# Turning the attention output from token rows to channel rows: from eight PE transpositions to sixteen DVE block transpositions per layer

## The chip, the cores and the metric

The kernel runs on one core of one Trainium2 chip. The metric is the device time of one execution in microseconds (us). A core has a matrix engine (PE, with its weight loads shown as PEld), a vector engine (DVE), an activation engine (ACT), a general engine (POOL) and a queue that issues the weight transfers (SP). Each engine runs its own list of instructions in order; they meet at semaphores.

## What is computed

Two layers of a decoder trunk over 256 tokens with 1024 channels. Each layer is: a gated feed-forward block, a token-mixing block, and a second gated feed-forward block. In the mixing block one projection `w_in` gives the queries, keys and values of four heads, three inputs of a short convolution and two sets of 1024 gate channels. The part that the change touches is this one:

```python
attn = diff_attention(q1, q2, k1, k2, vh, rel_bias, lam)
attn = rmsnorm(attn, subln_g[l], SUBLN_EPS) * (1.0 - lambda_init)
y_attn = attn.reshape(B, T, ATTN_W) @ w_branch_attn[l]
y_conv = (c_b * causal_depthwise_conv(c_c * c_u, conv_w[l])) @ w_branch_conv[l]
merged = jax.nn.sigmoid(g_attn) * y_attn + jax.nn.sigmoid(g_conv) * y_conv
x = x + merged @ w_out[l]
```

## The kernel before, in words

Activations lie with channels on the 128 partitions and tokens along the row, so that a matrix product takes a 128x128 piece of a weight as the stationary operand and 256 tokens as the moving one. The attention output comes out the other way, with tokens on the partitions (`attn`: head, token half, 128 channels), and must be turned before it meets `w_branch_attn`.

Every float32 product is made of three: the weight and the activation are each split into a rounded part and a remainder. Weights come in **units** of four 128x256 pieces (512 KB). For a unit, SP loads `raw`, ACT rounds it to `w_hi` (`hi()`, L502), DVE subtracts to get `w_lo` (`lo()`, L818), and PE runs 16 matmuls in four steps of two wide ones with `w_hi` (L1232, or L1236 in halves) and two narrow ones with `w_lo` (L1241). There are four slots of each buffer. A slot's `raw` is loaded again once DVE has made the `lo` of the unit four before; `hi()` waits for its load and until PE has used the unit four before. ACT and DVE prepare about three units ahead of PE. Two units make a set of accumulator banks; ACT copies one half out (`copy_acc`, L514) and DVE adds the other half (`sum_acc`, L830) and scales the sum (`gate_pair` by way of `scaled`, L893).

The order on each engine is written out by hand. Behind the heads' loop stand twelve **gate units**, the last columns of `w_in`. During them ACT and DVE norm the attention output: ACT squares it (L721), DVE and ACT make the reciprocal root, and ACT scales the rows of `attn` (L744, `attn_scaled`). DVE meanwhile does the convolution's taps (L1115) and its last product (L1146). PE turns `attn` between gate unit 9 and gate unit 10 by eight transpositions into the banks `score` and `mixed` (L1406, `attn_turned`). ACT brings these back to `attn` with the norm's gain (L753) and rounds them into `mix` (L759, `attn_hi`); DVE makes the remainder (L1151, `mix_lo`). Gate units 10, 11 and 12 follow on PE, and then the **branch units**: units 1 and 2 multiply `mix`'s attention half and wait for the first `mix_lo`, units 3 and 4 its convolution half and wait for the second (L1157); a second round of four units follows, then the output projection. The DVE list in this stretch reads: last convolution product, `lo` of gate unit 12, `lo` of branch unit 1, `gate_pair` of gate units 9 and 10, the remainder of `mix`, `lo` of branch units 2 and 3, the convolution's remainder, `gate_pair` of gate units 11 and 12, `lo` of branch unit 4.

Of the kernel before, what the change touches and what calls it, by code (L numbers as in the profile page):

```python
# [25 lines left out]
F32 = mybir.dt.float32  # L26
F32R = mybir.dt.float32r
ACT = mybir.ActivationFunctionType
ALU = mybir.AluOpType
AX = mybir.AxisListType  # L30

P = 128
D_MODEL, SEQ, DEPTH = 1024, 256, 2
# [3 lines left out]
N_HEADS = ATTN_W // V_DIM  # L37
# [13 lines left out]
QT = SEQ // P  # L51
PAIR = 2
COLS = PAIR * P
UK = 4
RING = 4
LEAD = 3
# [36 lines left out]
P_MIX, P_FFN2, P_NEXT, P_CONV, P_SUBLN, P_LAM = 0, KT, 2 * KT, 3 * KT, 3 * KT + CONV_K * CONV_T, \  # L93
# [55 lines left out]
def wait(eng, *pairs):  # L149


    for _, value in pairs:
        if not isinstance(value, int):
            eng.compute_val(value)
    for sem, value in pairs:
        eng.wait_ge(sem, value)


def trunk(nc, x, norm_ffn1_g, ffn1_w_gate, ffn1_w_up, ffn1_w_down, norm_mix_g, w_in,
# [3 lines left out]
    with ExitStack() as ctx:  # L163
        def sb(name, shape, dt=F32):
            return ctx.enter_context(nc.sbuf_tensor(name, [P, *shape], dt))
# [16 lines left out]
        mix = hm[:, KT:2 * KT, :]  # L182

        proj = sb("proj", [3 * N_HEADS + 1, SEQ])
# [38 lines left out]
        prob_t = sb("prob_t", [KEYS])  # L223
        v_tok = sb("v_tok", [QT, V_DIM])
        attn = sb("attn", [N_HEADS, QT, V_DIM])
        attn_sq = sb("attn_sq", [N_HEADS * QT])
        attn_ms = sb("attn_ms", [N_HEADS * QT])
        attn_inv = sb("attn_inv", [N_HEADS * QT])
# [2 lines left out]
        ident = sb("ident", [P])  # L231
        mean_ones = sb("mean_ones", [P])
        pars = sb("pars", [DEPTH, PARS])
        cur = sb("cur", [PARS])
# [25 lines left out]
        side = [score[:, 0, :], score[:, 1, :], ps_c, ps_d]  # L260
# [220 lines left out]
        def _(act):  # L481
# [9 lines left out]
            layers = Count()  # L491
# [6 lines left out]
            def hi(tiles=UK):  # L498

                s = slot[0] % RING  # L500
                wait(act, (loaded[s], loads.now + 16), (used, split.now + 1))
                nc.scalar.copy(w_hi[:, s, 0:tiles, :], raw[:, s, 0:tiles, :]).then_inc(hi_split, 1)  # L502
                split.add()
                slot[0] += 1
                if slot[0] % RING == 0:
                    loads.add(16)
# [163 lines left out]
            for l in range(DEPTH):  # L670
# [77 lines left out]
                copy_acc(2)  # L748

                hi()  # L750
                wait(act, (attn_turned, layers.now))
                for b in range(2):
                    last = nc.scalar.activation(  # L753
                        attn[:, 2 * b:2 * b + 2].rearrange("p h t d -> p (h t d)"), side[b], ACT.Copy,
                        scale=cur[:, P_SUBLN:P_SUBLN + 1])
                last.then_inc(attn_gained, 1)
                hi()
                wait(act, (attn_gained, layers.now))
                nc.scalar.copy(mix[:, 0:N_HEADS, 0:SEQ],  # L759
                               attn[:, :, :, :].rearrange("p h t d -> p h (t d)")).then_inc(attn_hi, 1)  # L760
                copy_acc(2)
                hi()
                hi()
# [29 lines left out]
        def _(dve):  # L793
# [19 lines left out]
            def lo(tiles=UK):  # L813


                s = slot[0] % RING
                wait(dve, (hi_split, split.now + 1))
                nc.vector.tensor_tensor(w_lo[:, s, 0:tiles, :], raw[:, s, 0:tiles, :], w_hi[:, s, 0:tiles, :],  # L818
                                        ALU.subtract).then_inc(lo_split, 1)
                split.add()  # L820
                slot[0] += 1
# [224 lines left out]
            for l in range(DEPTH):  # L1046
# [60 lines left out]
                def gate_pair(i, j):  # L1107
                    t = (HEAD_ITERS + i) * 2 * PAIR + j * PAIR
                    scaled(late[:, t:t + PAIR, :], rstd)

                def taps(k):
                    d = CONV_K - 1 - k
                    for t in range(CONV_T):
                        tap = P_CONV + k * CONV_T + t
                        last = nc.vector.scalar_tensor_tensor(  # L1115
                            out=conv[:, t, d:], in0=conv_in[:, t, 0:SEQ - d], scalar=cur[:, tap:tap + 1],
                            in1=conv[:, t, d:], op0=ALU.mult, op1=ALU.add)
                    own(last)
# [25 lines left out]
                gate_pair(1, 1)  # L1144

                nc.vector.tensor_tensor(conv, conv, conv_b, ALU.mult).then_inc(conv_ready, 1)  # L1146
                lo()
                lo()
                gate_pair(2, 0)
                wait(dve, (attn_hi, layers.now))  # L1150
                nc.vector.tensor_tensor(mix[:, 0:N_HEADS, SEQ:2 * SEQ],  # L1151
                                        attn[:, :, :, :].rearrange("p h t d -> p h (t d)"),
                                        mix[:, 0:N_HEADS, 0:SEQ], ALU.subtract).then_inc(mix_lo, 1)
                lo()
                lo()
                wait(dve, (conv_hi, layers.now))
# [52 lines left out]
        def _(pe):  # L1209
# [139 lines left out]
            for l in range(DEPTH):  # L1349
                ffn()  # L1350
                normed_sets(QKV_ITERS)

                def first_unit():
                    multiply(new_set(), [xm[:, k, :] for k in range(UK)], True, False)

                def other_units():
                    multiply(acc[(sets.fixed - 1) % ACCS], [xm[:, k, :] for k in range(UK, KT)], False, True)
                    first_unit()  # L1360
                    multiply(acc[(sets.fixed - 1) % ACCS], [xm[:, k, :] for k in range(UK, KT)], False, True)

                first_unit()
                with loop(pe, HEAD_ITERS, {unit: 4, sets: 2, head: 1}):
                    head.add()


                    wait(pe, (head_copied, head.now + layers.now))
                    for sm in range(2):
                        half = slice(sm * HEAD_DIM, (sm + 1) * HEAD_DIM)  # L1370
                        nc.tensor.matmul(score[:, sm, 0:SEQ], head_qkv[half, 0, P:SEQ], head_qkv[half, 1, :],  # L1371
                                         start=True, stop=True)
                        mm = nc.tensor.matmul(score[:, sm, SEQ:KEYS], head_qkv[half, 0, 0:P],
                                              head_qkv[half, 1, 0:P], start=True, stop=True)
                    mm.then_inc(scored, 1)

                    wait(pe, (pv_read, head.now))
                    for t in range(QT):
                        mm = nc.tensor.transpose(v_ps[:, t * V_DIM:(t + 1) * V_DIM],  # L1379
                                                 head_qkv[:, 2, t * P:(t + 1) * P], ident[:, :])  # L1380
                    mm.then_inc(v_turned, 1)
                    other_units()
                    wait(pe, (prob_ready, head.now))
                    for b in range(KEYS // P):
                        mm = nc.tensor.transpose(prob_t_ps[:, b * P:(b + 1) * P], prob[:, b * P:(b + 1) * P],
                                                 ident[:, :])
                    mm.then_inc(prob_turned, 1)
                    first_unit()

                    wait(pe, (v_copied, head.now), (prob_copied, head.now))  # L1390
                    for k in range(QT):
                        nc.tensor.matmul(pv_ps[:, 1, :], prob_t[:, k * P:(k + 1) * P], v_tok[:, k, :],  # L1392
                                         start=(k == 0), stop=(k == QT - 1))
                    nc.tensor.matmul(pv_ps[:, 0, :], prob_t[:, SEQ:KEYS], v_tok[:, 0, :], start=True,
                                     stop=True).then_inc(pv_done, 1)

                with loop(pe, GATE_ITERS - 1, {unit: 4, sets: 2}):
                    other_units()
                    first_unit()

                layers.add()
                wait(pe, (attn_scaled, layers.now))
                for h in range(N_HEADS):
                    for t in range(QT):
                        col = ((h % 2) * QT + t) * P
                        mm = nc.tensor.transpose(side[h // 2][:, col:col + P], attn[:, h, t, :], ident[:, :])  # L1406
                mm.then_inc(attn_turned, 1)
                other_units()

                mixes.add(2)  # L1410
                with loop(pe, BRANCH_ITERS, {unit: 4, sets: 4}):
                    for n in range(2):
                        for j in range(2):
                            multiply(new_set(merge_sets[2 * n + j], len(merge_sets)), [mix[:, n * UK + k, :] for k in range(UK)], True, True,
                                     (mix_lo, mixes.now - 1 + n), halves=False)
                branch_pairs.add(XPAIRS)
                for i in range(OUT_ITERS):
                    two_sets(merged, merged_lo, branch_pairs, in_turn=i == 0, halves=False)
                pairs.add(XPAIRS)
                ffn(last=l == DEPTH - 1)  # L1420
# [24 lines left out]
```

## Time and profile before

| what | value |
|---|---|
| median of 3 runs | 1100.95 us (1100.9 to 1101.44) |
| profiled execution, its own time | 1100.44 us |
| span of the profiled execution | 1098.7 us |
| PE busy | 1082.2 us, 98% of the span, 6404 matmuls |
| DVE busy | 816.4 us, 74% |
| ACT busy | 635.7 us, 58% |
| mean granted TensorE clock | 0.995 of full speed |

The profiled execution has 1.7 us around its span. "Busy" is time in which an engine has an instruction in flight. A wait is put down to the engine whose semaphore came last. Times in the stretches below are microseconds from the start of the span. The two layers are 536.9 us apart in the stretch that matters, and the second repeats the first there to within some hundredths of a microsecond, so rows of the first layer stand for both.

### The profile page before, as it was taken

The page shows a single profiled execution, that of the slowest core. Times are in us where ns is not written, and L with a number is a line of the kernel's source. Part 1 is how long each engine was busy: PE and PEld are TensorE (multiplying, and loading weights), DVE is VectorE, ACT ScalarE, POOL GpSimd, SP SyncE. Part 2 cuts the span into 40 slices and gives each one's busy share as a digit, 9 for nine tenths or more (in the row PEclk, how much of TensorE's full clock was granted, in tenths as well). Part 3 has the DMA queues.
Part 4 walks back from the last instruction along what each step waited for, and adds up shares of the span by engine and source line. Part 5 has one row for each costly group of instructions (what it writes and reads, how often), then busy time and mean ns, then how long its engine had stood idle before and what let it go on. Part 6 is the DMA issues. An engine that isn't in the chain of part 4 may idle for free.

```text
span 1098.7 us, 19086 instructions
## 1 busy us (share of the span) xinstructions
PE 1082.2 (98%) x6404; PEld 952.9 (87%) x6404; DVE 816.4 (74%) x1004; ACT 635.7 (58%) x903; POOL 20.1 (2%) x39
## 2 busy tenths in 40 slices
PE   6999999999999999999999999999999999999997
PEld 5888888888899988888888888888888998888886
DVE  5876766878798887776787776668788988777653
ACT  7665644556675665654565555446667756655642
POOL 5100000000000000000000000000000000000000
PEclk8999999999999999999999999999999999999999
DMA  8766556655565566565566665566455655665562
GB/s 220 237 192 200 175 166 199 192 181 160 162 191 189 171 189 200 172 198 172 183 190 206 190 191 171 184 204 198 145 161 181 203 181 182 197 195 178 186 194 75
DMA packets 196420, 202.18 MB, mean 184 GB/s; under 512 B 7888, under 2 KB 189168, under 8 KB 196384
## 3 DMA queue, kind: packets, MB, share of 16 engines
q1 hardware_dynamic: 194112, 199.25, 58.8%
q0 software_dynamic: 1136, 2.40, 1.0%
q8 instruction: 22, 0.36, 0.1%
q10 hardware_dynamic: 1136, 0.05, 0.1%
q14 instruction: 14, 0.11, 0.0%
HBM read 199.85 MB, written 1.84 MB: 184 GB/s over the span
## 4 chain that ended last, share of the span: by engine, by line
PE 96%; DVE 1%; ACT 1%; DMA 1%; issue 0%; SPq 0%; ACTq 0%; DVEq 0%
PE acc L1232 54%; PE acc L1241 29%; PE acc L1236 4%; PE acc L1304 2%; PE acc L1305 2%; PE acc L1303 2%; DMA raw<-in_ffn_w_gate_dram 1%; PE mixed L1236 1%; PE score L1236 1%; PE score L1371 0%; PE mixed L1241 0%; PE score L1241 0%; DVE w_lo L818 0%; PE mixed L1392 0%; PE mixed L1379 0%
## 5 line engine op out<-in xcount | busy, mean ns | idle before, releaser
L1232 PE MATMUL acc<-xm,w_hi 128*128 128x512 f32 x2048 | 647.9, 398 | 3.4 <-ACT xt L637 3.1
L818 DVE TENSOR_TENSOR w_lo<-raw,w_hi 128x1024 fp32r<-128x1024 f32 x382 | 452.0, 1205 | 140.5 <-ACT w_hi L502 140.2
L1241 PEld LDWEIGHTS acc<-xm,w_lo 128*128 128x128 f32 x2048 | 385.9, 188 | 91.3
L502 ACT CAST w_hi<-raw 128x1024 fp32r<-128x1024 f32 x382 | 386.4, 1034 | 123.8 <-PE acc L1241 88.1
L1241 PE MATMUL acc<-xm,w_lo 128*128 128x256 f32 x2048 | 403.6, 278 | 0.0
L1232 PEld LDWEIGHTS acc<-xm,w_hi 128*128 128x128 f32 x2048 | 313.4, 189 | 4.2 <-ACT xt L637 3.4
L1232 PE MATMUL acc<-hm,w_hi 128*128 128x512 f32 x528 | 165.8, 395 | 0.0
L514 ACT COPY acc_lo<-acc 128x512 f32<-128x512 f32 x140 | 81.8, 584 | 123.0 <-PE acc L1241 121.8
L1241 PEld LDWEIGHTS acc<-hm,w_lo 128*128 128x128 f32 x720 | 129.1, 189 | 23.4
L1241 PE MATMUL acc<-hm,w_lo 128*128 128x256 f32 x720 | 142.4, 279 | 0.0
L830 DVE TENSOR_TENSOR sum<-acc,acc_lo 128x512 f32<-128x512 f32 x140 | 96.4, 688 | 43.6 <-ACT acc_lo L514 43.4
L1232 PEld LDWEIGHTS acc<-hm,w_hi 128*128 128x128 f32 x528 | 80.4, 189 | 0.0
L612 ACT CAST hm<-ffn_store 128x512 f32 (+1 forms) x44 | 27.3, 621 | 76.8 <-DVE ffn_store L977 76.8
L1236 PE MATMUL acc<-hm,w_hi 128*128 128x256 f32 x384 | 61.7, 283 | 0.0
L980 DVE TENSOR_TENSOR hm<-ffn_store,hm 128x512 f32 (+1 forms) x44 | 30.5, 692 | 33.7 <-ACT hm L612 33.7
L1236 PEld LDWEIGHTS acc<-hm,w_hi 128*128 128x128 f32 x384 | 53.0, 192 | 0.0
L605 ACT ACTIVATE ffn_store<-sum 128x512 f32<-128x512 f32 x44 | 27.9, 633 | 28.8 <-DVE sum L965 28.4
L523 ACT ACTIVATE square<-xt 128x512 f32 (+1 forms) x20 | 12.7, 633 | 48.5 <-DVE xt L1005 30.9
L977 DVE TENSOR_TENSOR ffn_store<-sum,ffn_store 128x512 f32<-128x512 f32 x44 | 30.5, 693 | 6.5 <-DVE sum L830 2.7
L1303 PE MATMUL acc<-w_hi,hm 128*128 128x512 f32 x88 | 34.3, 390 | 0.0
L1305 PE MATMUL acc<-w_lo,hm 128*128 128x512 f32 x88 | 34.2, 389 | 0.0
L1304 PE MATMUL acc<-w_hi,hm 128*128 128x512 f32 x88 | 34.2, 389 | 0.0
(163 smaller groups left out, 557.4 us busy)
## 6 DMA issues: line engine op xcount, KB each, us to landing
raw<-in_ffn_w_gate_dram SPq DMA_DIRECT2D x88, 512.0 KB, 4.7
raw<-in_ffn_w_up_dram SPq DMA_DIRECT2D x88, 512.0 KB, 4.0
raw<-in_ffn_w_down_dram SPq DMA_DIRECT2D x82, 512.0 KB, 4.7
raw<-in_w_in_dram SPq DMA_DIRECT2D x80, 512.0 KB, 4.4
raw<-in_w_out_dram SPq DMA_DIRECT2D x16, 512.0 KB, 4.0
raw<-in_w_branch_attn_dram SPq DMA_DIRECT2D x8, 512.0 KB, 3.6
raw<-in_w_branch_conv_dram SPq DMA_DIRECT2D x8, 512.0 KB, 3.7
raw<-in_ffn_w_down_dram SPq DMA_DIRECT2D x12, 256.0 KB, 3.2
```

The source lines that it names most:

```text
L502: nc.scalar.copy(w_hi[:, s, 0:tiles, :], raw[:, s, 0:tiles, :]).then_inc(hi_split, 1)
L514: nc.scalar.copy(acc_lo[s][:, :, :], acc[s][:, :, SEQ:2 * SEQ]).then_inc(acc_copied, 1)
L818: nc.vector.tensor_tensor(w_lo[:, s, 0:tiles, :], raw[:, s, 0:tiles, :], w_hi[:, s, 0:tiles, :], ALU.subtract).then_inc(lo_split, 1)
L830: nc.vector.tensor_tensor(sums[s][:, :, :], acc[s][:, :, 0:SEQ], acc_lo[s][:, :, :], ALU.add).then_inc(acc_summed, 1)
L977: nc.vector.tensor_tensor(hid[:, :, :], up, silu[:, :, :], ALU.mult).then_inc(hid_ready, 1)
L980: nc.vector.tensor_tensor(h_at[:, :, SEQ:2 * SEQ], hid[:, :, :], h_at[:, :, 0:SEQ], ALU.subtract).then_inc(hid_lo, 1)
L1232: nc.tensor.matmul(banks[:, m, :], w_hi[:, r, k, cols], x[:, 0:2 * SEQ], start=first and k == 0, stop=False, skip_group_check=True)
L1236: nc.tensor.matmul(banks[:, m, 0:SEQ], w_hi[:, r, k, cols], x[:, at_x:at_x + SEQ], start=first and k == 0 and at_x == 0, stop=False, skip_ ...
L1241: mm = nc.tensor.matmul(banks[:, m, 0:SEQ], w_lo[:, r, k, cols], x[:, 0:SEQ], start=False, stop=last and k == ends, skip_group_check=True)
L1303: nc.tensor.matmul(s[:, t, :], xh, wh, start=kt == 0, stop=False, skip_group_check=True)
L1304: nc.tensor.matmul(s[:, t, :], xl, wh, start=False, stop=False, skip_group_check=True)
L1305: mm = nc.tensor.matmul(s[:, t, :], xh, wl, start=False, stop=kt == FT - 1, skip_group_check=True)
```

## The change

The eight PE transpositions per layer go. DVE turns `attn` in blocks of 32 by 32 instead: each instruction takes 32 partitions (a quarter of the tokens of each token half) and 32 channels of all four heads and both token halves, so eight blocks and 256 elements per partition, and writes them to the 32 partitions of those channels in `turned`, a view of the first four rows of `proj`. Sixteen such instructions cover all pairs of a quarter of the tokens and a quarter of the channels. They stand in two groups of eight around the `lo` of gate unit 12. ACT then makes the rounded part with the gain in one pass from `turned`, where it used two passes over 512 columns from the banks and one over 1024. DVE's remainder now multiplies by the gain itself. On ACT the `hi` of branch unit 1 moves ahead of the wait for the turned rows.

```diff
+        turned = proj[:, 0:N_HEADS, :]
...
                 hi()
+                hi()
                 wait(act, (attn_turned, layers.now))
-                for b in range(2):
-                    last = nc.scalar.activation(
-                        attn[:, 2 * b:2 * b + 2].rearrange("p h t d -> p (h t d)"), side[b], ACT.Copy,
-                        scale=cur[:, P_SUBLN:P_SUBLN + 1])
-                last.then_inc(attn_gained, 1)
-                hi()
-                wait(act, (attn_gained, layers.now))
-                nc.scalar.copy(mix[:, 0:N_HEADS, 0:SEQ],
-                               attn[:, :, :, :].rearrange("p h t d -> p h (t d)")).then_inc(attn_hi, 1)
+                nc.scalar.activation(mix[:, 0:N_HEADS, 0:SEQ], turned[:, :, :], ACT.Copy,
+                                     scale=cur[:, P_SUBLN:P_SUBLN + 1]).then_inc(attn_hi, 1)
                 copy_acc(2)
...
+                def turn_quarters(first):
+
+                    for b in (first, first + 1):
+                        for a in range(P // QUARTER):
+                            tok, col = (slice(q * QUARTER, (q + 1) * QUARTER) for q in (a, b))
+                            last = nc.vector.transpose(
+                                turned[col, :, :].rearrange("p h (t n) -> p (h t) n", t=QT)[:, :, tok],
+                                attn[tok, :, :, col].rearrange("p h t d -> p (h t) d"))
+                    if first:
+                        last.then_inc(attn_turned, 1)
...
                 nc.vector.tensor_tensor(conv, conv, conv_b, ALU.mult).then_inc(conv_ready, 1)
+                wait(dve, (attn_scaled, layers.now))
+                turn_quarters(0)
                 lo()
+                turn_quarters(2)
                 lo()
                 gate_pair(2, 0)
                 wait(dve, (attn_hi, layers.now))
-                nc.vector.tensor_tensor(mix[:, 0:N_HEADS, SEQ:2 * SEQ],
-                                        attn[:, :, :, :].rearrange("p h t d -> p h (t d)"),
-                                        mix[:, 0:N_HEADS, 0:SEQ], ALU.subtract).then_inc(mix_lo, 1)
+                nc.vector.scalar_tensor_tensor(out=mix[:, 0:N_HEADS, SEQ:2 * SEQ], in0=turned[:, :, :],
+                                               scalar=cur[:, P_SUBLN:P_SUBLN + 1],
+                                               in1=mix[:, 0:N_HEADS, 0:SEQ].bitcast(F32), op0=ALU.mult,
+                                               op1=ALU.subtract).then_inc(mix_lo, 1)
...
                 layers.add()
-                wait(pe, (attn_scaled, layers.now))
-                for h in range(N_HEADS):
-                    for t in range(QT):
-                        col = ((h % 2) * QT + t) * P
-                        mm = nc.tensor.transpose(side[h // 2][:, col:col + P], attn[:, h, t, :], ident[:, :])
-                mm.then_inc(attn_turned, 1)
                 other_units()
```

The list of DVE before, from the last convolution product to the convolution's remainder (`late` holds the convolution and the gates, `hm` holds `mix`):

```order
L1146 TENSOR_TENSOR late<-late 128x1024
L818 TENSOR_TENSOR w_lo<-raw,w_hi 128x1024 [waits hi_split] x2
L830 TENSOR_TENSOR sum<-acc,acc_lo 128x512 [waits acc_copied]
L893 TENSOR_TENSOR late<-sum,rstd 128x512 [waits acc_summed]
L1151 TENSOR_TENSOR hm<-attn,hm 128x4x256 [waits attn_hi]
L818 TENSOR_TENSOR w_lo<-raw,w_hi 128x1024 [waits hi_split] x2
L1157 TENSOR_TENSOR hm<-late,hm 128x4x256 [waits conv_hi]
```

The same stretch of DVE in the changed kernel, where line numbers have shifted (`proj` is what `turned` is a view of):

```order
L1153 TENSOR_TENSOR late<-late 128x1024
L1112 STREAM_TRANSPOSE proj<-attn 32x8x32 [waits attn_scaled]
L1112 STREAM_TRANSPOSE proj<-attn 32x8x32 x7
L814 TENSOR_TENSOR w_lo<-raw,w_hi 128x1024 [waits hi_split]
L1112 STREAM_TRANSPOSE proj<-attn 32x8x32 x8
L814 TENSOR_TENSOR w_lo<-raw,w_hi 128x1024 [waits hi_split]
L826 TENSOR_TENSOR sum<-acc,acc_lo 128x512 [waits acc_copied]
L889 TENSOR_TENSOR late<-sum,rstd 128x512 [waits acc_summed]
L1161 SCALAR_TENSOR_TENSOR hm<-proj,cur,hm 128x4x256 [waits attn_hi]
L814 TENSOR_TENSOR w_lo<-raw,w_hi 128x1024 [waits hi_split] x2
L1168 TENSOR_TENSOR hm<-late,hm 128x4x256 [waits conv_hi]
```

Sixteen instructions have come in, eight ahead of the `lo` of gate unit 12 and eight ahead of that of branch unit 1; everything behind them keeps its order.

The list of ACT before, from the `hi` of gate unit 12 to the `hi` of branch unit 2:

```order
L502 CAST w_hi<-raw 128x1024 [waits used,loaded3]
L753 ACTIVATE attn<-score,cur 128x512 [waits attn_turned]
L753 ACTIVATE attn<-score,cur 128x512
L502 CAST w_hi<-raw 128x1024 [waits used,loaded0]
L759 CAST hm<-attn 128x4x256 [waits attn_gained]
L514 COPY acc_lo<-acc 128x512 [waits acc_summed,used]
L502 CAST w_hi<-raw 128x1024 [waits used,loaded1]
```

The same stretch of ACT in the changed kernel:

```order
L504 CAST w_hi<-raw 128x1024 [waits used,loaded3]
L504 CAST w_hi<-raw 128x1024 [waits used,loaded0]
L755 ACTIVATE hm<-proj,cur 128x4x256 [waits attn_turned]
L516 COPY acc_lo<-acc 128x512 [waits acc_summed,used]
L504 CAST w_hi<-raw 128x1024 [waits used,loaded1]
```

The wait for `attn_turned` now stands behind the `hi` of branch unit 1 and directly ahead of the copy of gate units 9 and 10, and DVE signals it where PE did.

## Rows read from the trace of the kernel before

**Rows 1.** Page, busy time of each engine and the chain that ended last.

```profile
PE 1082.2 (98%) x6404; PEld 952.9 (87%) x6404; DVE 816.4 (74%) x1004; ACT 635.7 (58%) x903; POOL 20.1 (2%) x39
...
PE 96%; DVE 1%; ACT 1%; DMA 1%; issue 0%; SPq 0%; ACTq 0%; DVEq 0%
```

**Rows 2.** Timeline of PE: start, length, line, tiles, count; gate unit 10 to branch unit 2.

```profile
314.46 1.03 PE L1406 MATMUL score<-ident,attn 128*128 128x128 f32 x8
315.25 0.70 PE L1232 MATMUL acc<-xm,w_hi 128*128 128x512 f32 x2
...
320.91 0.63 PE L1232 MATMUL acc<-xm,w_hi 128*128 128x512 f32 x2
...
323.69 0.64 PE L1236 MATMUL score<-hm,w_hi 128*128 128x256 f32 x4
...
326.56 0.64 PE L1236 MATMUL mixed<-hm,w_hi 128*128 128x256 f32 x4
```

**Rows 3.** Timeline of DVE, the same stretch; idle time before a row would stand in brackets.

```profile
315.83 1.22 DVE L1146 TENSOR_TENSOR late<-late 128x1024 f32<-128x1024 f32 x1
316.96 2.35 DVE L818 TENSOR_TENSOR w_lo<-raw,w_hi 128x1024 fp32r<-128x1024 f32 x2
319.23 0.68 DVE L830 TENSOR_TENSOR sum<-acc,acc_lo 128x512 f32<-128x512 f32 x1
...
320.56 1.22 DVE L1151 TENSOR_TENSOR hm<-attn,hm 128x1024 fp32r<-128x1024 f32 x1
...
326.52 1.22 DVE L818 TENSOR_TENSOR w_lo<-raw,w_hi 128x1024 fp32r<-128x1024 f32 x1
```

**Rows 4.** Timeline of ACT, the same stretch.

```profile
315.54 1.27 ACT L753 ACTIVATE attn<-score,cur 128x512 f32<-128x512 f32 x2 [2.13 <-PE score L1406]
...
317.63 1.05 ACT L759 CAST hm<-attn 128x1024 fp32r<-128x1024 f32 x1
318.58 0.60 ACT L514 COPY acc_lo<-acc 128x512 f32<-128x512 f32 x1
```

**Rows 5.** Timeline of DVE, other places: instructions with 254 to 512 elements per partition.

```profile
308.82 1.66 DVE L1115 SCALAR_TENSOR_TENSOR late<-late,cur 128x254 f32<-128x254 f32 x4
...
381.10 0.42 DVE L873 SCALAR_TENSOR_TENSOR newton<-inv 128x256 f32<-128x256 f32 x1 [0.48 <-ACT inv L532]
381.55 0.43 DVE L875 TENSOR_TENSOR newton<-newton,mean_sq 128x256 f32<-128x256 f32 x1
...
382.48 0.29 DVE L964 TENSOR_SCALAR half_rstd<-rstd 128x256 f32<-128x256 f32 x1
382.69 0.68 DVE L965 TENSOR_TENSOR sum<-sum,rstd 128x512 f32<-128x512 f32 x1
```

**Rows 6.** DVE groups by form: the one on 32 partitions (busy us, mean ns).

```profile
L1031 DVE TENSOR_TENSOR hm<-table,hm 32x512 fp32r<-32x512 f32 x1 | 0.7, 678 | 0.0
```

**Rows 7.** Timeline of PE, its start: the longest idle time between matmuls.

```profile
14.19 1.22 PE L1232 MATMUL acc<-xm,w_hi 128*128 128x512 f32 x2 [3.13 <-ACT xt L637]
...
19.47 0.67 PE L1232 MATMUL acc<-xm,w_hi 128*128 128x512 f32 x2
```

**Rows 8.** Stretches of 1 us: PE, PEld, DVE, ACT, POOL busy, granted clock, DMA share, GB/s.

```profile
12.00:13.00 1.00, 0.00 (x0) 0.00 (x0) 0.84 (x1) 1.00 (x3) 1.00 (x2) 0.87 1.09 346
...
18.00:19.00 1.00, 1.00 (x4) 0.86 (x4) 1.00 (x3) 1.00 (x4) 1.00 (x2) 0.50 0.52 6
19.00:20.00 1.00, 1.00 (x6) 0.87 (x5) 1.00 (x2) 1.00 (x4) 1.00 (x3) 0.71 0.64 126
...
1091.00:1092.00 1.00, 0.50 (x3) 0.07 (x1) 0.21 (x2) 0.70 (x3) 0.00 (x0) 1.00 0.00 0
...
1094.00:1095.00 1.00, 0.00 (x0) 0.00 (x0) 0.70 (x4) 0.99 (x3) 0.00 (x0) 0.89 0.26 100
```

**Rows 9.** DMA issues from 300 to 335 us: count, KB each, median us to landing.

```profile
raw<-in_w_branch_conv_dram SPq DMA_DIRECT2D x4, 512.0 KB, 3.4
```

More of the change, by code:

```diff
@@ L53 @@
 COLS = PAIR * P
+QUARTER = 32
 UK = 4
```

## The prediction

> **What bounds the kernel now.** I read the page first: PE is busy 98% of the span, and the chain that ended last runs through PE for 96% [rows 1]. So time is lost or won where PE's work changes, or where PE is made to wait. Then the timelines of PE, DVE and ACT where the change lies. PE goes without a gap from gate unit 9 through its transpositions to the branch units [rows 2]. DVE has no bracket from its last convolution product to the remainder of `mix` [rows 3], so it has no idle time there for new work; only its lead over PE can absorb any. Leads, from the same rows: the `lo` of gate unit 12 is the first of the pair that starts at 316.96, done at 318.1, and PE takes it at 320.91, 2.8 us later. Branch unit 1 needs the remainder of `mix`, done at 320.56 + 1.22 = 321.78; PE starts it at 323.69, 1.9 us later. The sum below asks whether sixteen instructions fit into 1.9 us. ACT in that stretch stands 2.13 us for PE's transpositions [rows 4].
>
> **What the change takes away.** On PE, gate unit 10 starts 0.79 us after the first transposition [rows 2]; so much comes off, twice (two layers): 1.6 us if nothing else happens. On ACT two passes of 1.27 us together go, and the 1.05 us pass becomes one with a factor [rows 4]. ACT is not on the path, so this counts only through what stands behind the wait for the turned rows. I price the new pass between 1.05 (same shape, no factor) and 1.27 us (two passes with a factor) and take 1.15; the choice moves the result by 0.2 us per layer.
>
> **What one block transposition costs.** The trace has none, so I bound it. An instruction on 32 partitions costs what one on 128 does: 678 ns for 512 elements [rows 6] against 0.68 us [rows 3, 5]. So elements per partition count, 256 here. Below: a one-input operation over 256 elements gives way to the next after 382.69 - 382.48 = 0.21 us [rows 5]. Above: if four-byte elements took two passes, the price of 512 elements, 0.68 us. Between them: a tap over 254 elements that waits for nothing starts (1.66 - 0.48) / 3 = 0.39 us after the one before, if each tap lasts about 0.48 us [rows 5]; of two dependent operations over 256 elements the second starts 0.45 us after the first [rows 5]. I take **0.45 us**, the row of operations that do not overlap, and in the middle of the two ends: each transposition reads other partitions than the one before, and no row shows such a pair overlapping. The Trainium skill (VectorE: DVE Perf Modes, section "Two Vector instructions with no wait between them") states that a vector instruction whose input or output starts in another group of 32 partitions than the last one's is held until all earlier ones have finished. By it the spacing is not below an operation's own length; without it, one would take the taps' spacing or less, and the sum below would come out some 2 us lower in all. No row of before shows such a change of partitions.
>
> **The new path, first layer.** DVE is free for the first transposition at 316.96 [rows 3].
> - Eight of them: 8 x 0.45 = 3.6, to 320.56. The `lo` of gate unit 12 follows and ends 1.22 later, at 321.78. PE, which no longer transposes, begins gate unit 10 at 314.46; a unit takes 323.69 - 320.91 = 2.78 [rows 2], so it wants unit 12 at 320.0 and waits 1.8 us. It ends unit 12 at 324.6.
> - DVE goes on 1.13 after that `lo` began (2.35 for two less 1.22), at 321.69; eight more end at 325.29. Only now is `attn_turned` given.
> - ACT starts its pass 0.05 later (from L514's end at 319.18 to L830's start at 319.23 is such a step [rows 3, 4]), at 325.34. The copy of gate units 9 and 10, queued behind it, starts 1.05 later (L759 to L514 shows 0.95 for a pass of 1.05 [rows 4]), at 326.39, and ends at 326.99.
> - DVE has made the `lo` of branch unit 1 meanwhile (325.29 to 326.5) and waits for the copy: its sum starts at 327.04, the remainder of `mix` 1.33 later (319.23 to 320.56 [rows 3]), at 328.37, and ends 1.22 later, at 329.6. The rounded part, which it also needs, is ready at 326.5.
> - PE starts branch unit 1 at 329.65 instead of 323.69: **6.0 us later**. It has stood idle 5.0 us since unit 12.
>
> In general the shift per layer is 16 x T - 1.2 us for a price T, so the change breaks even at 16 x T = 1.2, T = 0.075 us.
>
> **What follows behind it.** At branch unit 1, DVE and ACT are 7.8 us later than before (328.37 against 320.56) and PE 6.0, so later leads shrink by 1.8. The `lo` of branch unit 4 was done at 326.52 + 1.22 = 327.74 [rows 3], while PE takes that unit three units of 2.87 after 323.69, at 332.3 [rows 2]: 4.6 of lead become 2.8, and nothing stalls again. SP's loads go one for one with the `lo` of the unit four before. The load of branch unit 4 is issued at 321.8 instead of 318.1 and lands 3.4 later [rows 9], at 325.2; ACT reaches its `hi` only behind the copies, after 331. Covered, and if it were not, PE would wait at most for that one `lo`. DVE's remainder gets a factor in the same pass; a product with a factor costs 0.42 us and one without 0.43 [rows 5], so nothing. No time comes back: PE has no idle time further on to shorten.
>
> **The clock.** PE idle for 5 us is new, and its price is in the trace. At its start PE stands 3.13 us before 14.19 [rows 7]; the granted clock falls from 2.4 to 1.2 GHz within that idle time (0.87 in 12 to 13) and stays there until about 19.4 (0.50, then 0.71 [rows 8]). The four steps of its first unit take 19.47 - 14.19 = 5.28 us [rows 7] where a unit takes 2.78: 2.5 us lost. At the end PE stops at about 1091.5, and the clock falls between 1094 and 1095 [rows 8], about 3.3 us later. An idle time of 5.0 us is longer than both, so I forecast a fall in each layer, and 2.5 us for it, on the path since PE is the bound again at once. Bounds: nothing, or 2.5.
>
> **The sum.** Per layer 6.0 + 2.5 = 8.5 us; two layers 17.0. On the profiled execution's 1100.44 us that is 1117.4. The median of the runs, 1100.95, stands 0.5 above, so I forecast **1118.0 us**, 1.5% slower. A measurement of this kernel can tell about 0.2%, 2.2 us, from no change.
>
> **The rivals.**
> - **The clock stays up** in one layer or both: the idle time is broken by unit 12, and the falls in the trace come after other patterns of work. With the same prices 1115.5 or 1113.0. Chance 0.22.
> - **Transpositions follow more closely**, as dense as 256-element work with overlap (0.34 us, one operation's 0.43 less the 0.09 by which a 1.22 us `lo` overlaps the next [rows 3, 5]): the shift is 16 x 0.34 - 1.2 = 4.2 per layer, the idle time 4.2; 1114.4 with the clock's fall, 1109.4 without. Against it: partitions change at each instruction. Chance 0.10.
> - **Four-byte blocks take double**: T = 0.68, shift 9.7; with the clock 1125.4. Nothing in the trace speaks for or against; half of its chance lies between 0.5 and 0.68. Chance 0.15.
> - **Not slower: transpositions run side by side.** They touch a quarter of the partitions each; if quarters work at once, four at a time cost 4 x 0.45 = 1.8 us per layer, and the shift is 0.6: 1102.1, no measurable change. Below 1.2 us for all sixteen it turns into a gain, down to 2 x 0.79 less, 1099.4. For it: different partitions. Against it: 32 partitions cost as much as 128 in the only row there is [rows 6], and DVE starts its list in order. Chance 0.04. The Trainium skill (Vector Engine (DVE) Microarchitecture Reference, section 3.8) says that an instruction on up to 32 partitions runs on the first of the engine's four banks whatever its partitions; by it they cannot run side by side and this rival falls. No run here shows that yet.
> - That the change does not do what it says I rule out: the order of DVE's list shows sixteen transposing instructions per layer and PE's has no transposition of `attn` left.
>
> **How the numbers follow.** Forecast 0.45 (T from 0.40 to 0.50, both falls), rivals 0.22, 0.10, 0.15 and 0.04, and 0.04 for what I have not seen. The range runs from 1109.0, just below the close transpositions without a fall, to 1124.0, T near 0.64 with both falls. Outside are most of the doubled case, the side-by-side case and the unseen, under 0.2. Slower by over 0.2% in all but the side-by-side case and a part of the unseen: 0.94; within 0.2% 0.03; faster 0.03.
>
> **What would show it.** In the profile of the changed kernel: sixteen transpositions per layer with starts about 0.45 us apart; two new waits of PE per layer, some 1.8 us for the `lo` of gate unit 12 and some 5 us for the remainder of `mix`; DVE idle about half a microsecond for ACT's copy ahead of its sum; a granted clock near 0.5 for some 5 us from branch unit 1 on; and no further waits of PE. It would be wrong if transpositions took under 0.3 or over 0.55 us each, if the clock stayed at full speed, or if PE waited again behind branch unit 1.

## The result and the profile after

The changed kernel takes 1117.18 us (median of 4 runs, 1116.76 to 1117.63); the kernel before took 1100.93 us (1100.9 to 1101.44) beside it. The ratio is 1.0149, interval 1.0137 to 1.0161: 16.3 us slower, against 17.0 forecast. The profiled execution took 1117.63 us with a span of 1115.9 us, 17.2 us more than before.

The page first: busy times, and the chain that ended last. Both answer to [rows 1].

```profile
PE 1086.8 (97%) x6388; PEld 956.2 (86%) x6388; DVE 830.8 (74%) x1036; ACT 634.5 (57%) x899; POOL 20.2 (2%) x39
...
PE 91%; DVE 5%; ACT 2%; issue 1%; DMA 1%; SPq 0%; ACTq 0%; DVEq 0%
```

Sixteen matmuls fewer and 32 DVE instructions more, as the order of the lists said. But PE's share of the chain fell from 96% to 91%: the end now also hangs on DVE (5%) and ACT (2%). The waits of PE say where (us in total, times, longest):

```profile
PE score L1247 <- DVE hm L1161: 9.6, 2, 4.8
...
PE acc L1243 <- DVE w_lo L814: 4.4, 4, 1.7
```

Two waits per layer are new: 4.8 us for the remainder of `mix` (L1161), 1.7 us for a `lo` (L814; the other two of the four, under 0.5 us each, stand in the first 40 us). The groups of the three new kinds of instruction, by form (busy us, mean ns, idle time before):

```profile
L1112 DVE STREAM_TRANSPOSE proj<-attn 32x256 f32<-32x256 f32 x32 | 13.9, 435 | 0.4
...
L1161 DVE SCALAR_TENSOR_TENSOR hm<-proj,cur,hm 128x1024 fp32r<-128x1024 f32 x2 | 2.6, 1278 | 0.0
L755 ACT ACTIVATE hm<-proj,cur 128x1024 fp32r<-128x1024 f32 x2 | 2.3, 1150 | 19.3 <-DVE proj L1112 19.3
```

The timeline of DVE in the first layer, the stretch of [rows 3]:

```profile
316.07 1.22 DVE L1153 TENSOR_TENSOR late<-late 128x1024 f32<-128x1024 f32 x1
317.20 3.56 DVE L1112 STREAM_TRANSPOSE proj<-attn 32x256 f32<-32x256 f32 x8
320.78 1.23 DVE L814 TENSOR_TENSOR w_lo<-raw,w_hi 128x1024 fp32r<-128x1024 f32 x1
322.04 3.60 DVE L1112 STREAM_TRANSPOSE proj<-attn 32x256 f32<-32x256 f32 x8
325.66 1.23 DVE L814 TENSOR_TENSOR w_lo<-raw,w_hi 128x1024 fp32r<-128x1024 f32 x1
327.32 0.69 DVE L826 TENSOR_TENSOR sum<-acc,acc_lo 128x512 f32<-128x512 f32 x1 [0.43 <-ACT acc_lo L516]
...
328.65 1.28 DVE L1161 SCALAR_TENSOR_TENSOR hm<-proj,cur,hm 128x1024 fp32r<-128x1024 f32 x1
...
334.58 1.22 DVE L814 TENSOR_TENSOR w_lo<-raw,w_hi 128x1024 fp32r<-128x1024 f32 x1
```

The last convolution product starts 0.24 us later here than in [rows 3] (316.07 against 315.83); this execution was that much behind before it reached the change, so 0.24 comes off when times of the two are compared. Eight transpositions start 0.446 us apart: the group lasts 3.56 and one instruction 0.435, and (3.56 - 0.435) / 7 = 0.446. Nothing is idle between 316.07 and the wait for ACT's copy (0.43). The timeline of ACT, [rows 4] before:

```profile
325.67 1.15 ACT L755 ACTIVATE hm<-proj,cur 128x1024 fp32r<-128x1024 f32 x1 [9.67 <-DVE proj L1112]
326.72 0.57 ACT L516 COPY acc_lo<-acc 128x512 f32<-128x512 f32 x1
```

ACT's wait of 2.13 us for PE has become one of 9.67 us for DVE, and the copy of gate units 9 and 10 is queued behind it. The timeline of PE, both layers: gate unit 12, branch unit 1, then the starts of branch units 2 and 3.

```profile
322.15 0.70 PE L1243 MATMUL acc<-xm,w_hi 128*128 128x512 f32 x2 [1.73 <-DVE w_lo L814]
...
329.99 1.22 PE L1247 MATMUL score<-hm,w_hi 128*128 128x256 f32 x4 [4.80 <-DVE hm L1161]
...
335.08 0.64 PE L1247 MATMUL mixed<-hm,w_hi 128*128 128x256 f32 x4
...
867.27 0.70 PE L1243 MATMUL acc<-xm,w_hi 128*128 128x512 f32 x2 [1.73 <-DVE w_lo L814]
...
875.11 1.22 PE L1247 MATMUL score<-hm,w_hi 128*128 128x256 f32 x4 [4.82 <-DVE hm L1161]
...
880.39 0.90 PE L1247 MATMUL mixed<-hm,w_hi 128*128 128x256 f32 x4
...
883.52 0.64 PE L1247 MATMUL acc<-hm,w_hi 128*128 128x256 f32 x4
```

Branch unit 1 starts at 329.99 instead of 323.69 [rows 2], less 0.24: 6.06 us later. It then takes 335.08 - 329.99 = 5.09 us where it took 2.87: 2.2 lost. In the second layer branch units 1 and 2 take 883.52 - 875.11 = 8.41 where two took 5.75 (323.69 to 329.44 before): 2.7 lost. The stretches of 1 us, with the columns of [rows 8], tell why:

```profile
321.00:322.00 1.00, 0.00 (x0) 0.00 (x0) 1.00 (x1) 0.00 (x0) 0.00 (x0) 1.00 0.00 0
...
327.00:328.00 1.00, 0.00 (x0) 0.00 (x0) 0.68 (x1) 1.00 (x2) 0.00 (x0) 1.00 0.01 4
328.00:329.00 1.00, 0.00 (x0) 0.00 (x0) 0.97 (x3) 1.00 (x2) 0.00 (x0) 0.50 0.92 283
...
333.00:334.00 1.00, 1.00 (x7) 1.00 (x7) 0.96 (x3) 1.00 (x2) 0.00 (x0) 0.50 1.09 360
334.00:335.00 1.00, 1.00 (x7) 1.00 (x7) 1.00 (x2) 0.02 (x1) 0.00 (x0) 0.58 0.63 157
335.00:336.00 1.00, 1.00 (x11) 1.00 (x10) 0.88 (x2) 0.67 (x1) 0.00 (x0) 1.00 0.85 292
...
880.00:881.00 1.00, 1.00 (x6) 1.00 (x6) 0.92 (x1) 0.31 (x1) 0.00 (x0) 0.52 0.80 272
```

The sixth column behind the length of the stretch is the granted clock. While PE stands idle it falls to 0.50 of full speed, 1.2 GHz, and returns to 2.4 GHz only as branch unit 1 ends: seven matmuls in a microsecond at 0.50, eleven at 1.00. In the first layer it is back 4.8 us after the start of that unit (0.58 in 334 to 335), in the second 5.9 us after it (0.52 in 880 to 881); so the second layer loses more. The account of the layers is 6.06 + 2.2 in the first. In the second, branch unit 1 lies 875.11 - 329.99 = 545.12 behind that of the first, where it lay 536.90 behind before (860.59 against 323.69). Of these 8.22 us, 2.2 is the first layer's slow unit, so the second shift is 6.0; 2.7 follows. In all 6.06 + 2.2 + 6.0 + 2.7 = 17.0 of 17.2 us, and 0.24 was there at the start.

### The profile page after: what moved, and what is told of

It is laid out like the page before. It is cut to its first block, busy times and chain, and to the rows that moved or that the text cites. A ratio compares the mean times of both kernels' runs of the same rounds, so it can differ in the third digit from the quotient of the medians.

```text
span 1115.9 us, 19082 instructions
## 1 busy us (share of the span) xinstructions
PE 1086.8 (97%) x6388; PEld 956.2 (86%) x6388; DVE 830.8 (74%) x1036; ACT 634.5 (57%) x899; POOL 20.2 (2%) x39
## 4 chain that ended last, share of the span: by engine, by line
PE 91%; DVE 5%; ACT 2%; issue 1%; DMA 1%; SPq 0%; ACTq 0%; DVEq 0%
PE acc L1243 50%; PE acc L1252 27%; PE acc L1247 4%; PE acc L1316 2%; PE acc L1315 2%; PE acc L1314 2%; DVE proj L1112 1%; DVE w_lo L814 1%; PE score L1247 1%; DMA raw<-in_ffn_w_gate_dram 1%; PE mixed L1247 1%; DVE late L1122 1%; ACT w_hi L504 1%; DVE sum L826 0%; PE score L1382 0%
## 5 line engine op out<-in xcount | busy, mean ns | idle before, releaser
L814 DVE TENSOR_TENSOR w_lo<-raw,w_hi 128x1024 fp32r<-128x1024 f32 x382 | 452.2, 1206 | 141.1 <-ACT w_hi L504 140.7
```

## The experiments

The theory (A in the quoted texts) is that of the prediction: DVE has no room, so sixteen spacings of 0.446 us go onto the path of branch unit 1, less DVE's lead of 1.9 us and with its wait for ACT's copy added; what PE saves does not shorten that path. The idle time that this makes on PE costs the clock on top. Each edit is against the changed kernel. The kernel before took 1100.63 us (15 runs) beside the first four experiments told here, and 1100.37 us (7 runs) beside the other two.

### No transposition: is the new order itself at fault?

```diff
-                turn_quarters(0)
+                dve.sem_inc(attn_turned, 1)
                 lo()
-                turn_quarters(2)
```

> All sixteen transpositions of both layers are left out (the turned rows keep older values) and DVE signals at once; all else is as in the changed kernel. Theory A: the loss is the DVE time of the transpositions on the path to branch unit 1, 16 x T - 1.2 us per layer, and the clock's fall that follows the idle time. With T = 0, PE gains its 0.79 us per layer and nothing waits: 1099.4 us, no clock below full speed in the middle. Rival B: the new order itself costs (ACT's wait ahead of its copy, the one long pass, the remainder with a factor): PE would still wait at branch unit 1 and the time would stay above 1102.

Measured 1098.65 us (1098.49 to 1099.38), ratio 0.9983, interval 0.9973 to 0.9992. One row of DVE's and one of PE's timeline:

```profile
320.47 1.28 DVE L1160 SCALAR_TENSOR_TENSOR hm<-proj,cur,hm 128x1024 fp32r<-128x1024 f32 x1
```

```profile
322.73 0.64 PE L1246 MATMUL score<-hm,w_hi 128*128 128x256 f32 x4
```

No wait stands before branch unit 1; it starts 0.96 us sooner than before (323.69 [rows 2]). This execution was 0.09 ahead already (its last convolution product starts at 315.74, against 315.83), so 0.87 is the change's, near the 0.79 of PE's transpositions. The forecast, 1099.4, was reckoned from 1100.95; the kernel before took 0.3 less beside this run. So as long as the turned rows are there early, neither the moved `hi`, nor the one longer ACT pass, nor the factor on DVE costs time, and the rival B falls. In the changed kernel ACT's pass and DVE's remainder do stand on the path, and their lengths count. Taking the work off PE was worth 2.0 us, 0.18% (0.08 to 0.27%), with no replacement to pay for at all.

### Half of the transpositions: is the price per instruction?

The second group is left out, and `attn_turned` is given after the first.

```diff
-                    if first:
-                        last.then_inc(attn_turned, 1)
+                    last.then_inc(attn_turned, 1)
...
                 lo()
-                turn_quarters(2)
```

> Only the first eight transpositions are made (half of the channels keep older values) and the signal comes after them. Theory A: unit 12 still waits 1.7 us; branch unit 1 then follows DVE's own list (eight transpositions, two lo of 1.14, the sum and its scaling, the remainder) at about 325.7 in the first layer, 1.8 us later than before, with PE idle only about 0.8 us ahead of it, and the clock stays up: 1104.5 us. Rival C: the clock falls after any such pair of stalls: 2.2 to 2.7 us more per layer, 1109.4.

Measured 1104.27 us (1103.94 to 1104.53), ratio 1.0032, interval 1.0019 to 1.0044. PE's timeline:

```profile
322.12 0.70 PE L1241 MATMUL acc<-xm,w_hi 128*128 128x512 f32 x2 [1.74 <-DVE w_lo L814]
...
325.69 0.74 PE L1245 MATMUL score<-hm,w_hi 128*128 128x256 f32 x4 [0.55 <-DVE hm L1159]
```

The wait for unit 12 is whole, since the first eight make it; that for the remainder of `mix` is a ninth of what it was, and the granted clock stays at 1.00 behind it. The forecast of the theory, 1104.5, holds, and the rival C, 1109.4, falls. Against the kernel before beside each, the changed kernel loses 16.25 us and this one 3.64, so the second eight cost 12.6 us in two layers. They make branch unit 1 start 4.25 us later in the first: 329.99 less 0.24, against 325.69 less 0.19, by which this execution was behind before the change. Of these, 3.62 are the eight themselves (322.04 to 325.66 in the changed kernel), 0.43 is DVE's wait for ACT's copy, which is not there with half of them, and 0.2 is overlap lost between neighbours. Two layers make 8.5; the 4.1 that are left are what the two slow stretches can have cost. The next experiment measures the clock alone.

### PE kept busy through the wait

Between gate unit 12 and branch unit 1 PE makes 42 products of 256 columns into banks that are written anew before they are read.

```diff
                 other_units()
+                for n in range(42):
+                    nc.tensor.matmul(side[n % 2][:, 0:SEQ], xm[:, 0, 0:P], xm[:, 1, 0:SEQ], start=True, stop=True)
```

> PE runs 42 products of 256 columns, whose results nobody reads, between gate unit 12 and branch unit 1: about 4.5 us of work inside the 4.8 us for which it stood idle. Theory A: branch unit 1 starts when it did, the clock stays up, and the 2.2 us (first layer) and 2.7 us (second) that the half-speed stretch cost come back: 1112.4 us. Rival D: those first steps of branch unit 1 are slow for another reason (late operands), or the wait for unit 12 makes the clock fall by itself: 1117.

Measured 1113.03 us (1112.95 to 1113.17), ratio 1.0111, interval 1.0094 to 1.0128. PE's timeline, and a stretch of 2 us behind it:

```profile
325.02 5.20 PE L1415 MATMUL score<-xm 128*128 128x256 f32 x42
330.06 0.69 PE L1247 MATMUL score<-hm,w_hi 128*128 128x256 f32 x4
...
332.98 0.64 PE L1247 MATMUL mixed<-hm,w_hi 128*128 128x256 f32 x4
```

```profile
330.00:332.00 2.00, 2.00 (x18) 2.00 (x18) 2.00 (x2) 1.97 (x4) 0.00 (x0) 1.00 0.00 1
```

Branch unit 1 starts where it did (330.06 against 329.99) and takes 2.92 us instead of 5.09, at a granted clock of 1.00. So the rival D falls: late operands are not what made the unit slow, and the wait for gate unit 12, which is still there, brings no fall. Useless work made the kernel 4.15 us faster by the medians, and 3.85 if each is taken against the kernel before beside it (16.25 and 12.40 us slower). That is the clock's share of the 16.3; the rest, 12.4, is the wait itself, twice 6.06 but for 0.3.

### The remainder of `mix` ahead of the gates: what does the order on DVE cost?

On DVE the `gate_pair` of gate units 9 and 10, which waits for the copy behind ACT's pass, now follows the remainder.

```diff
-                gate_pair(2, 0)
                 wait(dve, (attn_hi, layers.now))
                 nc.vector.scalar_tensor_tensor(out=mix[:, 0:N_HEADS, SEQ:2 * SEQ], in0=turned[:, :, :],
...
+                gate_pair(2, 0)
```

> On DVE the remainder of the mix is made ahead of the sum and scaling of gate units 9 and 10. Theory A: it then starts at ACT's rounded part, about 326.9 in the first layer, instead of 328.65, branch unit 1 starts 1.75 us earlier per layer: 1113.7 us if the clock still falls; PE's idle time there is about 3.1 us, about as long as the one at the program's start, after which it did fall; 1108.9 if it stays up. Rival: something else holds branch unit 1: 1117.

Measured 1110.76 us (1110.64 to 1111.74), ratio 1.0093, interval 1.0076 to 1.011: between the two forecasts, 1113.7 with the clock's falls and 1108.9 without. DVE's timeline, PE's in both layers, and stretches of 1 us in both:

```profile
315.76 1.22 DVE L1153 TENSOR_TENSOR late<-late 128x1024 f32<-128x1024 f32 x1
...
326.55 1.28 DVE L1160 SCALAR_TENSOR_TENSOR hm<-proj,cur,hm 128x1024 fp32r<-128x1024 f32 x1
```

```profile
327.89 0.74 PE L1247 MATMUL score<-hm,w_hi 128*128 128x256 f32 x4 [3.00 <-DVE hm L1160]
...
869.32 1.18 PE L1247 MATMUL score<-hm,w_hi 128*128 128x256 f32 x4 [3.02 <-DVE hm L1160]
```

```profile
328.00:329.00 1.00, 1.00 (x9) 1.00 (x10) 0.97 (x2) 1.00 (x2) 0.00 (x0) 1.00 0.95 321
...
870.00:871.00 1.00, 1.00 (x7) 1.00 (x6) 1.00 (x2) 1.00 (x2) 0.00 (x0) 0.50 0.74 258
```

The remainder starts at 326.55 instead of 328.65; 0.31 of that this execution was ahead before the change (315.76 against 316.07), so it is 1.8 us sooner, and PE's wait is 3.0 instead of 4.8. ACT's queue is the smaller part: 0.43 was the wait for its copy, and 1.33 the sum and its scaling (327.32 to 328.65), which now stand behind the remainder. Two idle times of equal length then part: the clock stayed at 1.00 behind the first and was at 0.50 behind the second. Neither of the two forecasts covered that; one fall of two lies between them.

### The same, with PE kept busy

As the last one, with 25 products of 256 columns before branch unit 1.

> The remainder of the mix first, as in the experiment before, and 25 products of 256 columns in PE's idle time ahead of branch unit 1 (about 2.7 of 3.0 us). Theory A: what kept that experiment above 1108.9 us was a clock that fell in one layer of its profile; here it stays up and the time is 1108.8. Rival: two layers of something else are left, 1110.8.

Measured 1109.37 us (1108.56 to 1109.65), ratio 1.0082, interval 1.0066 to 1.0099. PE's timeline, and a stretch in the second layer:

```profile
324.20 3.16 PE L1415 MATMUL score<-xm 128*128 128x256 f32 x25
327.38 0.74 PE L1247 MATMUL score<-hm,w_hi 128*128 128x256 f32 x4
```

```profile
870.00:874.00 4.00, 4.00 (x36) 4.00 (x35) 3.97 (x5) 3.97 (x6) 0.00 (x0) 1.00 0.44 138
```

The fall in the second layer is gone. The time lies between the forecasts, 1108.8 and 1110.8, nearer the theory's. The medians differ by 1.4 us from the experiment before, but the intervals of the two ratios overlap; the rows of the clock separate the two kernels, their totals hardly do. By the medians this is the fastest of the kernels tried that turn all rows on DVE, and it is still 9 us slower than the one that turns them on PE.

### Twice as many transpositions of half the size: what holds them apart?

Each transposition becomes two of 128 elements, on the same partitions; the next pair changes partitions as before. If an instruction is held only where partitions change, one spacing in two should be short.

```diff
-                            last = nc.vector.transpose(
-                                turned[col, :, :].rearrange("p h (t n) -> p (h t) n", t=QT)[:, :, tok],
-                                attn[tok, :, :, col].rearrange("p h t d -> p (h t) d"))
+                            for h in (slice(0, 2), slice(2, 4)):
+                                last = nc.vector.transpose(
+                                    turned[col, h, :].rearrange("p h (t n) -> p (h t) n", t=QT)[:, :, tok],
+                                    attn[tok, h, :, col].rearrange("p h t d -> p (h t) d"))
```

> Each transposition of 256 elements becomes two of 128 (two heads each), on the same partitions for source and target, so that the second of a pair reads and writes where the first did. In the changed kernel sixteen starts lie 0.446 us apart, an instruction lasts 0.435. By length, one of 128 elements should last about 0.30 us. Theory H (a transposition is held back only where the partitions change): the second of a pair starts some 0.21 us after the first and the next pair 0.31 after that, a pair takes 0.52, a group of eight pairs 4.2 us instead of 3.57; about 2.4 us more in all: 1119.6. Rival (no transposition ever overlaps another): a pair takes 0.62, a group 4.95; 5.5 us more: 1122.7. Rival G (the price is per instruction): a pair takes 0.87.

Measured 1119.5 us (1118.44 to 1119.91), ratio 1.017, interval 1.0153 to 1.0187. DVE's timeline, three narrow windows that overlap (each row is a pair of instructions), then the whole group:

```profile
317.12 0.48 DVE L1113 STREAM_TRANSPOSE proj<-attn 32x128 f32<-32x128 f32 x2
317.35 0.57 DVE L1113 STREAM_TRANSPOSE proj<-attn 32x128 f32<-32x128 f32 x2
317.62 0.49 DVE L1113 STREAM_TRANSPOSE proj<-attn 32x128 f32<-32x128 f32 x2
...
317.12 4.05 DVE L1113 STREAM_TRANSPOSE proj<-attn 32x128 f32<-32x128 f32 x16
```

Starts are 317.12, 317.35 and 317.62: 0.23 us on the same partitions, 0.27 where they change. The first pair ends at 317.12 + 0.48 = 317.60, and the third instruction starts 0.02 us after that. The second, on the same partitions, starts before the first has ended: the first of a pair is 0.29 to 0.30 us long. The group takes 4.05 us (4.2 expected, 4.95 by the rival). By the Trainium skill (VectorE: DVE Perf Modes, section "Two Vector instructions with no wait between them") an instruction whose group of partitions differs from the last one's starts only when all earlier ones have finished, and these starts agree. So of the 0.446 us, 0.435 is the instruction's own length, and it does not overlap the next, because each one changes partitions. The neighbours in the changed kernel agree: the first transposition, on the partitions with which the product before it begins, starts 0.09 us before that product ends (317.20 against 316.07 + 1.22), while each `lo` behind a group and the second group itself, which begin on other partitions, start 0.02 to 0.03 after what stands before them has ended. A 256-element transposition has 1.8 times the price of a 128-element one (0.446 against 4.05 / 16 = 0.25): the price goes mostly with the elements.

The total agrees less cleanly than it looks. PE's waits and the clock went another way, PE's timeline and stretches of 1 us:

```profile
322.55 0.70 PE L1244 MATMUL acc<-xm,w_hi 128*128 128x512 f32 x2 [2.21 <-DVE w_lo L814]
```

```profile
323.00:324.00 1.00, 1.00 (x6) 0.86 (x5) 0.97 (x5) 0.00 (x0) 0.00 (x0) 0.66 0.36 54
324.00:325.00 1.00, 1.00 (x4) 0.83 (x4) 0.97 (x5) 0.00 (x0) 0.00 (x0) 0.50 1.02 359
...
326.00:327.00 1.00, 1.00 (x5) 0.73 (x3) 0.96 (x4) 0.45 (x1) 0.00 (x0) 0.63 0.00 0
...
329.00:330.00 1.00, 0.00 (x0) 0.00 (x0) 1.00 (x2) 1.00 (x3) 0.00 (x0) 1.00 0.85 249
330.00:331.00 1.00, 0.13 (x1) 0.13 (x1) 1.00 (x2) 1.00 (x2) 0.00 (x0) 0.57 0.78 272
```

The clock fell already in gate unit 12 (0.66 in 323 to 324), which cost nothing, since PE waited for DVE afterwards anyway; it rose while PE was at the end of that unit (0.63 in 326 to 327), and fell again just before branch unit 1. That the total comes within 0.1 us of the forecast, 1119.6, is therefore in part chance; the spacing is the evidence here.

## Why the prediction was right

Term by term, first layer, with 0.24 us taken off the times after:

| step | forecast | measured |
|---|---|---|
| one transposition, start to start | 0.45 | 0.446 |
| PE's wait for gate unit 12 | 1.8 | 1.73 |
| `lo` of gate unit 12 to the second group, start to start | 1.13 | 1.26 |
| ACT's pass: start, length | 325.34, 1.15 | 325.43, 1.15 |
| copy of gate units 9 and 10 starts | 326.39 | 326.48 |
| DVE's wait for it | about 0.5 | 0.43 |
| remainder of `mix`: start, length | 328.37, 1.22 | 328.41, 1.28 |
| branch unit 1 starts | 329.65 | 329.75 |
| PE's idle time before it | 5.0 | 4.80 |
| lost to the clock, layers 1 and 2 | 2.5, 2.5 | 2.2, 2.7 |

- **What bounds.** Reading the leads before the sum decided the sign. 1.9 us of lead and 0.79 us saved on PE stood against seven microseconds of new work on an engine that was 74% busy in the mean but had no idle time in that stretch [rows 3]. Without the transpositions there is no wait at all (1098.65 us), with half of them the sum holds too (1104.27 against 1104.5).
- **The price.** Taken in the middle of two bounds, from operations that do not overlap, for the reason that partitions change at each instruction. The split shows that this was the right reason for no overlap. That the length itself came so close was in part luck: no row before had a transposition, the two bounds, 0.21 and 0.68, lay far apart, and the 0.45 was read from two operations of which the second needs the first's result.
- **The factor in the remainder** was priced at nothing and costs 0.06 us (1.28 against 1.22). The forecast also let the second group overlap the `lo` before it, as two `lo` do; it does not, and 0.13 us more goes there (1.26 against 1.13). Both are small beside the 6.0.
- **Two readings of the rows** were slips on which nothing rests. The clock's return at the start, "about 19.4", is 19.6 by the 0.71 of [rows 8]. And [rows 5] does not show the 0.48 us of one tap (the 0.48 there is a wait).
- **What follows behind** was right: PE has no further wait. The `lo` of branch unit 4 is done at 334.58 + 1.22 = 335.80, about 5 us before PE can start that unit (335.08 and two units of 2.87, 340.8). The forecast said 2.8; the rest is the clock's fall, which slows PE and not DVE.
- **The clock** fell in both layers as forecast, and about 4 us (3.85 to 4.15) came back where PE was kept busy, a little less than the 4.9 of the rows. The reason given for the fall, 5.0 us of idle time against 3.13 and 3.3 before, holds only in part. In [rows 7, 8] PE stops at 14.19 - 3.13 = 11.06 and the clock falls between 12 and 13 (0.87 there), some 1.7 us later and not at the end of the 3.13; and with the remainder first, two idle times of 3.0 us went different ways. The price, 2.5 us, was right within 0.3 in each layer.
- **The rivals.** Transpositions side by side (0.04) fall: each starts 0.446 us after the one before, though they use different partitions. The Trainium skill (Vector Engine (DVE) Microarchitecture Reference, section 3.8), by which 32 partitions always run on the first bank, agrees with that number; so does the hold at a change of partitions, and no run here tells the two apart. Closer spacing (0.34) and double price (0.68) fall with it. The clock staying up (0.22) was a fair rival: it fell twice here, but once in two where the idle time was 3.0 us.

## What to carry to other kernels

Work moved off the busiest engine is paid for by the other engine's lead in that stretch, not by its idle share over the span: here 0.79 us of PE per layer was exchanged for 7.1 us of DVE where DVE led by 1.9. When a new wait stops TensorE, add the slow clock after it to the sum from rows of the same trace; here that was a quarter of the loss. And before such a change is built, leaving the work out altogether tells the most that it can win: 2.0 us.

## What was not expected

- **The length of an idle time alone does not tell whether the clock falls.** After 1.73 us (gate unit 12, both layers) it did not; after 2.21 us, in the split kernel, it did, once PE was back at work; after 3.00 us it did not and after 3.02 us it did, in two layers of one kernel. Nor does it fall at a fixed distance from PE's stop: in the changed kernel it fell 2.8 us after it in the first layer (325.19 to 328.0) and 3.8 in the second (870.29 to 874.1). In the split kernel it stayed at 1.00 through nearly the whole of the second idle time (329 to 330, with no matmul). What else decides stays open: no run here varied it alone.
- **New work on DVE silences the transfers.** SP loads a weight again only once its `lo` is made, so late `lo` instructions leave the queue empty. In the changed kernel nothing is moved from 320 to 323 us, where before 108 to 369 GB/s flowed in each of these stretches: the row of 321 to 322 above ends in a DMA share of 0.00 and 0 GB/s. It cost nothing here: none of PE's waits, in either kernel, is for a weight's load. What it would cost in a kernel bound by its transfers, no run here shows.
- **Not tried:** making room on DVE, by giving some 6 us of the convolution's taps per layer to another engine. By the run without transpositions it could win at most 2.0 us.
